# Who makes the remainders: the first block's mixers of a two-block fp32 model, re-dealt among the engines

## The edit

- GpSimd makes no remainders any more and does not rotate q and k; VectorE does both. It keeps its roots, masks and the gain of the gated mixer.
- The order on VectorE is that in which TensorE uses the pieces; qk and ah (6 pieces) come before the long convolution, guv and ab/ac (8) among its first taps, the output projection's first half (4) in rounds 4 to 7 of the search.
- For layer 1 the groups dadg and vqi (8 pieces) are loaded, rounded and split during layer 0's network, in its blocks 8 to 10.
- Buffers are re-homed for that: dadg's rounded part into `w_l[:, 3]`, vqi's into the scratch, qk's and ab/ac's into the second weight block; guv's load now waits for da and dg, as it takes the place of dadg's rounded part.
- TensorE takes dg before da and ah, ac before ab. Of the 32 modulation products 12 stay ahead of layer 1's transposes, 8 lie between them and 12 behind.
- The long convolution's layernorm moves behind the gated mixer, its transposes behind the first half of the output projection, and its silu on ScalarE behind the exponentials.

```diff
-IN_SUBS = 18
-DVE_STEPS, POOL_STEPS = 123, 14
+IN_SUBS = 30
+DADG, VQI, QK, AH, GUV, ABAC, OUT0, OUT1 = 0, 4, 8, 12, 14, 18, 22, 26
+DVE_STEPS, POOL_STEPS = 129, 8
...
+        high_at = lay.at
         riT = lay.take(3, T)
         rqT = lay.take(4, T)
         rel_at = lay.at
         rel = [lay.take(H, P), lay.take(H, T)]
         score = [lay.take(P), lay.take(T)]
         work = [lay.take(P), lay.take(T)]
+        assert lay.at == high_at + 4096 == BLOCK
+        zi_at = lay.at
+        zi = lay.take(NT, 320)
+        wi = lay.take(NT, H)
+        ra, rb = lay.take(5, HD), lay.take(5, HD)
+        ga, gc = lay.take(8, HD), lay.take(8, HD)
+        ri = lay.take(NT, 6, HD)
...
-        vqi_h = fw_l[:, 1, 0:4096]
-        dadg_h = rounded_place("dadg_h", "scratch", riT_at, 4096)
+        vqi_h = rounded_place("vqi_h", "scratch", high_at, 4096)
+        qk_h, ah_h = fw_l[:, 1, 0:4096], fw_l[:, 1, 4096:6144]
...
@@ SyncE: the loads @@
-                sp.dma_start(m[:, 2, :], w_in("dadg")).then_inc(m_in[2], 16)
-                if l:
+                if l == 0:
+                    sp.dma_start(m[:, 2, :], w_in("dadg")).then_inc(m_in[2], 16)
+                else:
                     sp.wait_ge(ada_step, ADA_STEPS * l)
                 sp.dma_start(m[:, 0, :], w_in("vqi")).then_inc(m_in[0], 16)
-                sp.dma_start(m[:, 1, :], w_in("qk")).then_inc(m_in[1], 16)
+                if l == 0:
+                    sp.dma_start(m[:, 1, :], w_in("qk")).then_inc(m_in[1], 16)
...
+                    layer_results(l - 1).ready(sp, "y3")
+                sp.dma_start(blocks_w[:, 0, 4096:6144], w_in("ah")).then_inc(ah_in, 16)
+                if l:
                     layer_results(l - 1).ready(sp, "mod")
+                    sp.dma_start(m[:, 1, :], w_in("qk")).then_inc(m_in[1], 16)
+                sp.dma_start(blocks_w[:, 0, 0:4096], w_in("abac")).then_inc(ab_in, 16)
+                res.ready(sp, "da")
+                res.ready(sp, "dg")
                 sp.dma_start(m[:, 3, :], w_in("guv")).then_inc(m_in[3], 16)
-                src = w_in("abac")
-                sp.wait_ge(drained[3], l * LAY.count[3] + 1)
-                sp.dma_start(blocks_w[:, 0, 0:4096], src).then_inc(ab_in, 16)
-                sp.dma_start(blocks_w[:, 0, 4096:6144], w_in("ah")).then_inc(ab_in, 16)
                 for s, job in ((0, "vqi1"), (1, "qk1")):
                     src = a["w_out"][l, :, s * 4096:(s + 1) * 4096]
                     res.ready(sp, job)
                     sp.dma_start(m[:, s, :], src).then_inc(m_in[s], 16)
                 src = ffn_part(0, 0, GU)
-                res.ready(sp, "ah")
...
+                if l == 0:
+                    sp.dma_start(m[:, 2, :], a["w_in"][1, :, IN_AT["dadg"]:IN_AT["dadg"] + 4096]).then_inc(m_in[2], 16)
...
@@ TensorE @@
+            def modulation_sums(l, which):
+                mod = layer_results(l)
+                if 0 in which:
+                    pe.wait_ge(ada_step, ADA_STEPS * (l + 1))
+                    mod.room(pe, "mod")
+                for o in which:
+                    n, k, row = (o // 16, o // 2 % KD, o % 2) if l == 0 else (o // KD, o % KD, 0)
+                    at = ((4 * row + 2 * n if l == 0 else 2 + 2 * n) + k // 4) * 512 + k % 4 * P
+                    col = (n * KD + k) * 2 + row
+                    ins = pe.matmul(bank[5][:, col:col + 1], acc[l][:, at:at + P], const[:, K_ONES:K_ONES + 1],
+                                    start=True, stop=True)
+                if len(which) and which[-1] == (31 if l == 0 else 15):
+                    mod.done(ins, "mod")
...
+                        if l and name == "tx1":
+                            modulation_sums(l - 1, range(12 + 4 * t, 16 + 4 * t))
...
+                if l:
+                    modulation_sums(l - 1, range(20, 32))
...
-                for n, name in enumerate(("da", "dg", "vqi", "qk")):
-                    if name != "dg":
-                        i = max(n - 1, 0)
-                        pe.wait_ge(w1_pool, 6 * l + 2 * i + 2)
-                        pe.wait_ge(w1_lo, 6 * l + 2 * i + 2)
-                    if n < 2:
-                        split_features(name, dadg_h[:, :], w_l[:, 2, :], n * T)
-                    else:
-                        for t in range(NT):
-                            split_tokens(name, *((vqi_h, w_l[:, 0, :]) if name == "vqi" else (dadg_h[:, :], w_l[:, 1, :])), t)
+                pe.wait_ge(in_lo, IN_SUBS * l + DADG + 4)
+                split_features("dg", w_l[:, 3, :], w_l[:, 2, :], T)
+                split_features("da", w_l[:, 3, :], w_l[:, 2, :], 0)
+                pe.wait_ge(in_lo, IN_SUBS * l + VQI + 4)
+                for t in range(NT):
+                    split_tokens("vqi", vqi_h[:, :], w_l[:, 0, :], t)
+                pe.wait_ge(in_lo, IN_SUBS * l + QK + 4)
+                for t in range(NT):
+                    split_tokens("qk", qk_h, w_l[:, 1, :], t)
...
-                pe.wait_ge(ab_lo, 6 * l + 6)
-                split_features("ab", vqi_h, fw_l[:, 0, 0:4096], 0)
-                split_features("ac", vqi_h, fw_l[:, 0, 0:4096], 256)
-                split_features("ah", fw_l[:, 1, 4096:6144], fw_l[:, 0, 4096:6144], 0)
...
+                split_features("ah", ah_h, fw_l[:, 0, 4096:6144], 0)
+                pe.wait_ge(in_lo, IN_SUBS * l + ABAC + 4)
+                split_features("ac", qk_h, fw_l[:, 0, 0:4096], 256)
+                split_features("ab", qk_h, fw_l[:, 0, 0:4096], 0)
...
@@ ScalarE @@
+                if l == 0:
+                    act.wait_ge(m_in[2], 16)
+                    rounded_in(w_l[:, 3, :], m[:, 2, :], range(4))
...
+                if l == 0:
+                    act.wait_ge(m_in[0], 16)
+                    rounded_in(vqi_h, m[:, 0, :], range(4))
+                act.wait_ge(m_in[1], 32 * l + 16)
+                rounded_in(qk_h, m[:, 1, :], range(4))
...
+                vqi_copy(0)
+                act.wait_ge(m_in[3], 16 * l + 16)
+                rounded_in(w_l[:, 2, :], m[:, 3, :], (0, 1))
+                vqi_copy(1)
+                rounded_in(w_l[:, 2, :], m[:, 3, :], (2, 3))
                 qk_copy(0)
-                act.wait_ge(m_in[3], 16 * l + 16)
-                rounded_in(w_l[:, 2, :], m[:, 3, :], range(4))
                 qk_copy(1)
+                act.wait_ge(ab_in, 16 * l + 16)
+                rounded_in(qk_h, blocks_w[:, 0, 0:4096], (0, 1))
...
+                    if l == 0 and b == 7:
+                        act.wait_ge(m_in[2], 32)
+                        rounded_in(w_l[:, 3, :], m[:, 2, :], range(4))
...
+                else:
+                    act.wait_ge(m_in[0], 48)
+                    act.wait_ge(block_used[1], B1 + 1)
+                    rounded_in(vqi_h, m[:, 0, :], range(4))
...
@@ VectorE @@
+                def rest_in(layer, first, low, raw, high, subs=range(4)):
+                    for n in subs:
                         at = slice(n * 1024, (n + 1) * 1024)
-                        dve.wait_ge(w1_hi, 12 * l + n0 + n + 1)
-                        dve.tensor_tensor(w_l[:, s, at], m[:, s, at], f32(high[:, at]), ALU.subtract).then_inc(w1_lo, 1)
+                        dve.wait_ge(in_hi, IN_SUBS * layer + first + n + 1)
+                        dve.tensor_tensor(low[:, at], raw[:, at], f32(high[:, at]), ALU.subtract).then_inc(in_lo, 1)
+                def rest_of_dadg(layer, subs=range(4)):
+                    rest_in(layer, DADG, w_l[:, 2, :], m[:, 2, :], w_l[:, 3, :], subs)
+                def rest_of_vqi(layer, subs=range(4)):
+                    rest_in(layer, VQI, w_l[:, 0, :], m[:, 0, :], vqi_h, subs)
...
-                rest_first(0, 2, dadg_h)
+                if l == 0:
+                    rest_of_dadg(0)
                 for n in range(4):
                     rest_of_h1(n)
-                rest_first(4, 0, vqi_h)
-                def rest_in(n0, slot_of, h_of, subs):
-                    for i, n in enumerate(subs):
-                        at = slice(n * 1024, (n + 1) * 1024)
-                        dve.wait_ge(in_hi, IN_SUBS * l + n0 + i + 1)
-                        dve.tensor_tensor(slot_of[0][:, at], slot_of[1][:, at], f32(h_of[:, at]), ALU.subtract).then_inc(in_lo, 1)
+                if l == 0:
+                    rest_of_vqi(0)
+                else:
+                    modulation(0)
+                rest_in(l, QK, w_l[:, 1, :], m[:, 1, :], qk_h)
+                rest_in(l, AH, fw_l[:, 0, 4096:6144], blocks_w[:, 0, 4096:6144], ah_h, range(2))
...
+                def rotate_qk(t):
+                    res.arrived(dve, f"qk{t}")
+                    z8 = zq[:, t, :].rearrange("p (h d) -> p h d", h=8)
+                    hd = HD // 2
+                    S.did(dve.tensor_tensor(ga, z8, cos2[:, t, :].unsqueeze(1).to_broadcast([P, 8, HD]), ALU.mult))
+                    S.did(dve.tensor_tensor(gc[:, :, 0:hd], z8[:, :, hd:HD],
+                                            sin2[:, t, 0:hd].unsqueeze(1).to_broadcast([P, 8, hd]), ALU.mult))
```

(142 more changed lines are left out.)

24 lines of the change are left out of this document (3 added, 21 removed), and 4 rows, old and new, of the table b.

## The program it belongs to

```python
def hybrid_layer(x, ...):                     # x: 256 tokens x 1024, fp32; two layers
    h = rmsnorm(x, g_mix)
    a_b, a_c, a_h, g_u, g_v, q, k, v, q_idx, k_idx, w_idx, da, dg = split(h @ w_in)
    mixed = concat(
        short_conv_mixer(a_b, a_c, a_h, w_conv_a),       # 3 taps
        gmlp_mixer(g_u, g_v, ln_g, ln_b, w_s, b_s),      # layernorm, then W_s per head
        dsa_mixer(q, k, v, q_idx, k_idx, w_idx),         # rotary; top 64 of the index scores; attention
        conformer_conv_mixer(da, dg, w_conf, ...))       # 31 taps, layernorm, silu
    x = x + mixed @ w_out
    h = rmsnorm(x, g_ffn)
    return x + (silu(h @ w_gate) * (h @ w_up)) @ w_down
```

## Baseline

| what | value |
|---|---|
| time, median of 3 (lowest, highest) | 1291.46 us (1290.04, 1295.35) |
| the profiled execution: time, span | 1293.9 us, 1292.1 us |
| granted TensorE clock, mean of the span | 0.931 |
| busy: TensorE, VectorE, ScalarE, GpSimd | 1145.1, 972.3, 658.9, 195.7 us |
| stretch 60 to 80 us: busy TensorE, VectorE, GpSimd; granted clock | 13.37, 19.90, 17.25 us of 20; 0.84 |
| stretch 80 to 100 us: the same | 16.64, 19.11, 0.59 us of 20; 0.70 |
| stretch 120 to 140 us: the same | 9.47, 19.18, 11.64 us of 20; 0.65 |
| GpSimd remainders in both layers' mixers, by operand form | 33.5, 29.9, 20.4, 11.5 us for 12, 12, 8, 4 pieces |
| layer 0: TensorE starts da; starts the output projection | 30.32 us, 142.46 us |
| layer 1: TensorE starts da; starts the output projection | 391.89 us, 503.81 us |

### Its profile

One profiled execution on the slowest core, in us unless ns is written; L12 is line 12 of the kernel. 1 busy time (PEld: TensorE's weight loads), 2 busy tenths in 40 slices (PEclk: granted clock), 3 DMA queues, 4 the chain that ended last, 5 costly groups with the idle time before them and its releaser, 6 DMA issues.

```text
span 1292.1 us, 17395 instructions
## 1 busy us (share of the span) xinstructions
PE 1145.1 (89%) x6560; PEld 992.5 (77%) x6560; DVE 972.3 (75%) x1516; ACT 658.9 (51%) x935; POOL 195.7 (15%) x169
## 2 busy tenths in 40 slices
PE   3878779999997686799999899996499999999996
PEld 3757579999986485699999895674488888888885
DVE  5699669888546997588986544365888898889887
ACT  5323443333343233444443344534388888978885
POOL 4544100000034533000000100173300000000000
PEclk9879789999988796899999899997599999999998
DMA  9313136665742213467765511104157778787873
GB/s 381 134 65 129 67 130 230 242 246 225 278 181 82 104 45 151 186 270 319 306 262 220 206 66 66 65 1 179 82 227 294 301 285 315 276 318 275 320 274 139
DMA packets 23523, 256.52 MB, mean 199 GB/s; under 512 B 3120, under 2 KB 3248, under 8 KB 4912
## 3 DMA queue, kind: packets, MB, share of 16 engines
q1 hardware_dynamic: 23472, 255.86, 51.0%
HBM read 254.80 MB, written 1.05 MB: 198 GB/s over the span
## 4 chain that ended last, share of the span: by engine, by line
PE 75%; DVE 18%; issue 3%; ACT 2%; DMA 1%; POOL 1%; SPq 0%; DVEq 0%; POOLq 0%; ACTq 0%
PE bank L638 21%; PE bank L640 20%; PE bank L639 20%; DVE scratch L1676 5%; PE bank L629 3%; PE bank L1127 3%; PE bank L1110 3%; DVE w_l L1634 1%; DVE h_l L1640 1%; PE bank L898 1%; DMA m<-in_w_in 1%; DVE scratch L1775 1%; DVE w_l L2068 1%; DVE scratch L1730 1%; PE bank L973 1%
## 5 line engine op out<-in xcount | busy, mean ns | idle before, releaser
L2068 DVE TENSOR_TENSOR w_l<-m,w_h 128x1024 fp32r<-128x1024 f32 x196 | 239.2, 1254 | 19.8 <-ACT w_h L1499 19.5
L640 PE MATMUL bank<-h_h,fw_l 128*128 128x256 f32 x800 | 224.4, 281 | 0.0
L638 PE MATMUL bank<-h_h,fw_h 128*128 128x256 f32 x704 | 199.6, 284 | 8.3 <-issue 8.3
L1499 ACT ACTIVATE w_h<-m 128x1024 fp32r<-128x1024 f32 x200 | 198.0, 1050 | 14.0 <-DMA m<-in_experts 13.9
L639 PE MATMUL bank<-h_l,fw_h 128*128 128x256 f32 x704 | 197.8, 281 | 0.0
L1835 DVE TENSOR_TENSOR fw_l<-blocks_w,fw_h 128x1024 fp32r<-128x1024 f32 x132 | 156.3, 1220 | 2.9 <-ACT fw_h L1336 2.5
L640 PEld LDWEIGHTS bank<-h_h,fw_l 128*128 128x128 f32 x800 | 152.1, 190 | 0.0
L638 PEld LDWEIGHTS bank<-h_h,fw_h 128*128 128x128 f32 x704 | 133.5, 190 | 10.4 <-issue 8.7
L639 PEld LDWEIGHTS bank<-h_l,fw_h 128*128 128x128 f32 x704 | 134.0, 190 | 1.8
L1336 ACT ACTIVATE fw_h<-blocks_w 128x1024 fp32r<-128x1024 f32 x132 | 129.7, 1050 | 3.8 <-DMA blocks_w<-in_ffn 3.8
L1356 ACT ACTIVATE acts<-bank 128x256 f32<-128x256 f32 x44 | 16.9, 385 | 220.4 <-PE bank L640 220.4
(11 more groups left out here) (367 smaller groups left out, 2679.4 us busy)
## 6 DMA issues: line engine op xcount, KB each, us to landing
m<-in_experts SPq DMA_DIRECT2D x50, 2048.0 KB, 7.4
blocks_w<-in_ffn SPq DMA_DIRECT2D x22, 2048.0 KB, 7.6
m<-in_w_ada SPq DMA_DIRECT2D x24, 1024.0 KB, 8.4
m<-in_w_in SPq DMA_DIRECT2D x11, 2048.0 KB, 13.7
blocks_w<-in_ffn SPq DMA_DIRECT2D x22, 1024.0 KB, 4.9
m<-in_w_out SPq DMA_DIRECT2D x6, 2048.0 KB, 7.3
blocks_w<-in_w_in SPq DMA_DIRECT2D x2, 2048.0 KB, 21.3
m<-in_b_ada SPq DMA_DIRECT2D x2, 2048.0 KB, 7.7
```

Of the source, the lines that this page charges most:

```text
L638: pe.matmul(out_, xh, wh, start=first and i == 0, stop=False, skip_group_check=True)
L640: ins = pe.matmul(out_, xl, wh, start=False, stop=last and i == n - 1, skip_group_check=True)
L1499: act.activation(w_h[:, c % 3, at], m[:, c % 4, at], ACT.Copy).then_inc(hi_ready, 1)
L2068: dve.tensor_tensor(w_l[:, c % 4, at], m[:, c % 4, at], f32(w_h[:, c % 3, at]), ALU.subtract).then_inc(lo_ready, 1)
```

## A guess before measuring

VectorE was taken to set the pace in both layers' mixers up to the output projection. Layer 0: 39 - 25 + 12, about 26 us; layer 1: 39 - 16 plus about 7, about 30; 1291 - 55 = 1236 us, 8 in 10 between 1218 and 1256.

## On the chip

Faster: a run takes 4.6% less time than it did.

The changed kernel takes 1231.72 us (median of 4 runs, 1231.02 to 1232.99), the kernel before 1291.16 us (median of 4, 1290.04 to 1295.35): ratio 0.9535, 95% interval 0.9512 to 0.9558. It is 59.4 us faster.

What follows compares the result with a forecast made beforehand.

Steps and rivals of the forecast that it cites:

- The main cause: In both layers' mixers, VectorE seems to stand still while a GpSimd tensor operation runs, so much of its busy time is not work.
- The estimate of the stretch: VectorE's excess durations beside GpSimd, added up over the timeline: some 39 us a layer, which the change takes away.
- the work term: VectorE's work up to the output projections: 39 us shed a layer, less 25 us added in layer 0 and 16 in layer 1.
- the idle term: VectorE waiting filled with moved pieces: 12 us in layer 0, in its wait for da and dg, and about 7 in layer 1.
- The output projections: Expected to start some 26 us earlier in layer 0 and 56 in layer 1, with little given back behind them.
- layer 1's extras: Eight pieces (9 us) made in the network, where VectorE has room, helping layer 1 to gain about 30 us against layer 0's 26.
- da and dg could start as soon as h is split: At layer 1's head, these products were to need no further wait once h is split; no separate size given.
- part of the 9.89 us of modulation products would slide under the norm: At layer 1's head, part of these 9.89 us was to run during the norm; the part's size was not given.
- TensorE without a gap: TensorE must run almost without a gap at full clock, capping the gain; its weight groups alone need some 70 us a layer.

## Review

### Why the prediction was right, and where its sum was off

The prediction was 1236 us (1218 to 1256), a gain of 55 us; measured were 1231.72 us and 59.4 us. Its mechanism holds; two of its terms were off in opposite directions, so that the sum came this close in part by luck.

**The main cause holds: GpSimd's tensor operations were holding VectorE up.** With GpSimd's remainders and rotations moved to VectorE and nothing else changed, the kernel took 1241.99 us: 49.1 of the 59.4 us, 83%. And with twelve GpSimd subtractions a layer, whose result nobody reads, added to the changed kernel, it took 1252.21 us, 20.5 us more; ten taps of the long convolution beside them took 20.78 us in place of 4.04, though no semaphore joined the engines. The gain does not come from TensorE getting the moved pieces sooner (1.155 us a piece on VectorE against 2.5 to 2.9 us on GpSimd): in the kernel before, no wait of TensorE in the mixers was put down to one of GpSimd's remainders, and the one longer wait that was put down to no engine ended right behind VectorE's pieces. It comes from VectorE's own work, which no longer stands still beside GpSimd's: the 60 taps of layer 0 took 41.0 us before and take 25.1 us after.

The Trainium skill says as much: in "SBUF — State Buffer", section "Who interferes with whom", VectorE and GpSimd share a port pair as an exclusive lock, and a VectorE instruction with two SBUF inputs contends with a GpSimd instruction that reads SBUF, while one with at most one SBUF input, outside the two-port modes, does not. The kernel before agrees. Around one pair of GpSimd remainders (5.33 us from 102.64 us on) its VectorE timeline reads:

```profile
102.66 3.03 DVE L1676 SCALAR_TENSOR_TENSOR scratch<-scratch,prm 128x256 f32<-128x256 f32 x2
...
105.68 0.27 DVE L1730 MATCH_REPLACE8 scratch<-scratch 128x128 f32<-128x128 f32 x1
...
105.94 0.40 DVE L1730 MATCH_REPLACE8 scratch<-scratch 128x256 f32<-128x256 f32 x1
106.26 2.38 DVE L1676 SCALAR_TENSOR_TENSOR scratch<-scratch,prm 128x256 f32<-128x256 f32 x2
```

Two taps, which read the padded input and the running sum in SBUF, take 3.03 and 2.38 us in place of 0.86; the search's steps between them, with one tensor input, keep their 0.27 and 0.40 us under the second GpSimd operation.

**The estimate of the stretch, 39 us a layer, was sound.** In layer 0, between before and after, the taps shed 15.9 us (41.0 to 25.1), the two rotations that VectorE had already about 8.6, h's remainder 4.7, dadg's and qk's four pieces on VectorE 4.9, the short convolution's taps 4.2 (5.83 to 1.66), its first products 2.0 and the long convolution's first products 2.1: some 42 us.

**Mis-sized: what the new work costs and what the idle time gives.** Up to layer 0's output projection the prediction had VectorE's work shrink by 14 us (39 less 25 of new work) and 12 us of its waiting filled. From the start to that point VectorE's busy time fell from 114.75 to 91.82 us, 22.9 us, and its idle time by 10.4. For layer 1 it had 23 us (39 less 16) and 7 of waiting filled; from layer 0's last sums on, busy time fell from 116.88 to 85.66 us, 31.2 us, and idle time did not fall at all (20.9 to 21.2 us). So the work term was too small by 17 us and the idle term too large by 9. The larger part of the first is new work that was charged in full although it is on no path: in both layers the last four pieces (4.6 us, made at 113.47 and 446.20 us) come after the output projection has begun (109.18 and 441.91 us). The rest is in the main the stretch, 42 us a layer and not 39.

The output projections began 33.3 and 61.9 us earlier than before (142.46 and 503.81 us), where 26 and 56 were forecast, and 1.5 and 2.1 us of that were given back behind them, up to the first sum into x.

**Missed: layer 1's extras.** The prediction counted 9 us for the two weight groups (dadg and vqi) split inside layer 0's network and put layer 1 ahead of layer 0, at 30 us. Up to the first sum into x, layer 0's mixers gained 31.8 us and layer 1's 28.8, and the network between them lost 0.8. With those groups split at the head of layer 1 instead, the kernel took 1233.72 us, and that head 33.91 us in place of 33.58: VectorE had idle time there for all eight pieces. That da and dg could start as soon as h is split was also wrong: h was split at 347.5 us, and TensorE, busy without a gap at a granted clock of 0.50, was with modulation products and the small products of 68 columns until 356.2 us. That part of the 9.89 us of modulation products would slide under the norm gave nothing measurable at the head: with all of them ahead of the transposes again it took 33.29 us, and the kernel 1234.57 us.

**Wrong, though the sum had no term for it: TensorE without a gap.** It was said to run almost gapless at full clock up to the output projection. It is busy for 18.1 to 18.8 of 20 us from 20 to 80 us and for 15.3 of the next 20. From 100 to 112 us it is granted 0.50 and has gaps between the small products of the gated mixer and the attention, as the kernel before had from 138 to 146 us. At the head of layer 1 it is granted 0.50 from 342 to 358 us, without a gap.

**What is left of the gain, 10.3 us,** comes with the rest of the change: the order of the pieces and of TensorE's products, the loads and the split inside the network. Against the kernel with GpSimd's work moved alone, the head of layer 1 is 5.0 us shorter (38.55 to 33.58) and layer 0's 1.1, which is no more than kernels with the same code there differ by. The mixers behind the heads are 3.2 and 3.1 us shorter. There the first four pieces of the output projection's weights have left the stretch between gated mixer and output projection for the search's rounds, and parts of the long convolution's layernorm have left it too; the runs do not separate the two. The network takes 1.1 us longer. Which edit makes the 5.0 us was not settled: undoing the early split of the weight groups or the split of the modulation products, each alone, did not bring them back. In the kernel with the move alone, 2.0 of them are TensorE's wait for h's remainder, which stands behind dadg's four pieces on VectorE; the other 3 are open.

### What to carry to other kernels

Before handing a busy VectorE's elementwise work to an idle GpSimd, look for what stretches beside it: the same instruction with two durations in one timeline is the sign. A helper that takes 2.5 to 2.9 us for a piece, and holds the other engine up for most of that, costs more than it takes over when the other engine makes the piece in 1.155 us; here taking back 25 us of work a layer freed some 42. Charge moved work only where it lies on the path, and before making something early, look at who else is the last to arrive at the place where it is used.

### What the runs showed of the hardware

- The two engines take turns. Beside added GpSimd subtractions of 1.90 us with 0.18 us between them, one VectorE tap gets in per operation (ten in 20.78 us, ten operations at 2.07 us). Where VectorE's pieces are long (four remainders, 10.32 us in place of 4.62), GpSimd's operations grow too, from 1.90 to 2.66 us.
- The other way round GpSimd can be kept out for several of VectorE's pieces in a row. Its mask of w_s took 1.09 us before and 7.62 us in the changed kernel (the row below). It began as the fourth of ten VectorE remainders in an unbroken row (22.31 to 33.74 us) ended, ran beside the other six, which kept their 1.155 us each, and ended at 34.25 us, right behind the last.

```profile
26.63 7.62 POOL L2343 TENSOR_SCALAR_AFFINE_SELECT scratch<-scratch 128x512 f32<-128x512 f32 x1 [15.74 <-DMA scratch<-in_w_s]
```

- A VectorE instruction with one tensor input was held as well: two tensor_scalar of 128x256, from SBUF to SBUF, took 1.78 us beside the added GpSimd subtractions and 0.74 us without. The Trainium skill, "SBUF — State Buffer", section "Who interferes with whom", names tensor_scalar among the operations that can enter a two-port mode and then contend; these rows agree.
- TensorE was busy for 4.00 of 4 us in window after window at a granted clock of 0.50, the 1.2 GHz level, while it ran transposes and products of one and 68 columns; with dg's and da's products it was 0.97 and 1.00 in the windows from 358 to 366 us.
